# First matrix of each expert in two loads of 4 MB, rows of 32 KB for a partition

**Profile.** The page is one execution under the profiler, slowest core; times in us unless marked ns, Lnnn a source line. Parts: engine busy times, 40 slices in busy tenths (PEclk is TensorE's granted clock), DMA queues, the critical chain, the costliest instruction groups (busy, mean ns, idle before and its releaser), DMA issues.

```text
span 1223.1 us, 17916 instructions
## 1 busy us (share of the span) xinstructions
PE 1121.2 (92%) x7120; PEld 552.1 (45%) x7121; DVE 388.2 (32%) x781; ACT 258.6 (21%) x382; POOL 126.3 (10%) x108
## 2 busy tenths in 40 slices
PE   7999898996999999999998999899999999999896
PEld 7978887983334333333333333334333333333332
DVE  7987956336212111211111111112111212111113
ACT  7654435445101001100000000001100111000002
POOL 7442234442000000000000000000000000000000
PEclk9999999998999999999999999999999999999999
DMA  7553334975999999999999999999999999999994
GB/s 263 174 152 105 107 111 151 408 239 210 411 429 428 428 429 428 428 429 429 428 429 428 428 429 428 429 429 429 429 429 429 428 429 428 429 429 429 429 429 198
DMA packets 49262, 444.15 MB, mean 363 GB/s; under 512 B 5664, under 2 KB 5712, under 8 KB 24400
## 3 DMA queue, kind: packets, MB, share of 16 engines
q1 hardware_dynamic: 48704, 441.64, 87.6%
q0 software_dynamic: 528, 2.10, 0.7%
HBM read 442.67 MB, written 1.05 MB: 363 GB/s over the span
## 4 chain that ended last, share of the span: by engine, by line
DMA 50%; PE 41%; DVE 6%; ACT 1%; issue 1%; SPq 0%; DVEq 0%; ACTq 0%
DMA expert_ring<-in_w_dram 50%; PE ps L1641 16%; PE ps L1327 12%; PE ps L1664 5%; PE ps L1673 1%; PE ps L1626 1%; PE ps L1424 1%; DVE w_lo L842 1%; PE ps L1516 1%; PE ps L1541 1%; DVE expert_ring L957 1%; DVE odd_down L996 0%; DVE expert_ring L943 0%; DVE expert_ring L958 0%; DVE expert_ring L968 0%
## 5 line engine op out<-in xcount | busy, mean ns | idle before, releaser
L1641 PE MATMUL ps<-expert_ring,front_ring 128*64 128x512 f32 x2048 | 458.6, 598 | 60.1 <-DMA expert_ring<-in_w_dram 55.6
L1641 PEld LDWEIGHTS ps<-expert_ring,front_ring 128*64 128x64 f32 x2048 | 139.6, 137 | 356.3 <-issue 245.3
L1272 DVE TENSOR_SCALAR front_ring<-ps 128x512 f32<-128x512 f32 x32 | 22.1, 692 | 430.2 <-PE ps L1584 430.2
L501 POOL TENSOR_TENSOR w_lo<-front_ring,w_hi 128x512 fp32r<-128x512 f32 x68 | 103.7, 1530 | 152.5 <-ACT w_hi L564 152.4
L800 ACT ACTIVATE front_ring<-front_ring 128x512 f32<-128x512 f32 x32 | 20.1, 629 | 466.6 <-DVE front_ring L1272 466.6
L1664 PE MATMUL ps<-expert_ring,front_ring 128*64 128x512 f32 x512 | 113.4, 595 | 2.1
L1664 PE MATMUL ps<-odd_down,front_ring 128*64 128x512 f32 x512 | 113.4, 595 | 0.9
L1286 DVE CAST front_ring<-bias_rows 128x64 bf16 x32 | 6.2, 195 | 248.8 <-PE ps L1664 248.8
L564 ACT ACTIVATE w_hi<-front_ring 128x1024 fp32r<-128x1024 f32 x68 | 71.2, 1054 | 46.4 <-PE ps L1327 45.1
L1664 PEld LDWEIGHTS ps<-expert_ring,front_ring 128*64 128x64 f32 x512 | 36.5, 137 | 69.6 <-issue 69.6
L1664 PEld LDWEIGHTS ps<-odd_down,front_ring 128*64 128x64 f32 x512 | 35.3, 137 | 69.6 <-issue 64.0
(11 more groups left out here) (249 smaller groups left out, 1138.5 us busy)
## 6 DMA issues: line engine op xcount, KB each, us to landing
expert_ring<-in_w_dram SPq DMA_DIRECT2D x159, 2048.0 KB, 24.1
odd_down<-in_w_dram SPq DMA_DIRECT2D x32, 2048.0 KB, 23.1
front_ring<-in_w_in_dram SPq DMA_DIRECT2D x28, 512.0 KB, 4.3
front_ring<-in_wkv_x_dram SPq DMA_DIRECT2D x16, 512.0 KB, 3.8
front_ring<-in_w_out_dram SPq DMA_DIRECT2D x8, 512.0 KB, 3.8
front_ring<-in_wq_x_dram SPq DMA_DIRECT2D x8, 512.0 KB, 4.9
front_ring<-in_wo_x_dram SPq DMA_DIRECT2D x8, 512.0 KB, 8.7
h<-in_x_dram SPq DMA_DIRECT2D x2, 512.0 KB, 3.7
```

Source lines behind the costliest of these rows:

```text
L501: nc.gpsimd.tensor_tensor(*weight_lo(w, 1), ALU.subtract).then_inc(lo_ready[1], 1)
L1272: nc.vector.tensor_scalar_min(as_banks(glu), h_pair[:, :, :, 0], LIMIT).then_inc(glu_ready, 1)
L1641: last = nc.tensor.matmul(ps[64 * j:64 * j + 64, 4 + c, :], src[:, k, :], expert_ring[:, k, j * 1024 + c * GW:j * 1024 + (c + 1) * GW], st ...
```

**Timings so far.**

- median of 3 runs: 1227.33 us
- profiled execution, its own time: 1224.79 us
- its span: 1223.1 us
- TensorE busy: 1121.2 us, 92% of the span
- VectorE, ScalarE, GpSimd busy: 388.2, 258.6, 126.3 us
- moved: 444.15 MB in 49262 packets, mean 363 GB/s
- chain that ended last: DMA 50%, PE 41%, DVE 6%
- granted TensorE clock: 0.994

**Task.**

```python
def moe_ffn(xn, w_router, b_router, w1, b1, w2, b2):
    logits = (xt @ w_router).astype(jnp.float32) + b_router.astype(jnp.float32)
    top_v, top_i = lax.top_k(logits, TOP_K)          # 4 of 32 experts for a token
    gates = jax.nn.softmax(top_v, axis=-1)
...
    def expert_block(args):
        xb, e = args
        hcat = xb @ w1[e] + b1[e]                    # 1024 -> 2048
        glu = jnp.minimum(hcat[:, 0::2], SWIGLU_LIMIT)
        lin = jnp.clip(hcat[:, 1::2], -SWIGLU_LIMIT, SWIGLU_LIMIT)
        act = glu * jax.nn.sigmoid(SWIGLU_ALPHA * glu) * (lin + 1.0)
        return act @ w2[e] + b2[e]                   # 1024 -> 1024
...
    out = jnp.zeros((T, D), jnp.float32).at[row_tok].add(ys.astype(jnp.float32) * row_g[:, None])
```

**Modification.** A load of `w1` takes 512 rows in place of 256: a partition gets four successive rows, 32 KB, and an expert has two such loads in place of four. A load waits until four slots are free, and an up unit until the load of its half has landed. Expert 1's first slice still goes ahead to `hn`; the three others of its half follow in one load. The gather and the gain take every fourth column in place of every second.

```diff
-        moe_rows = pbuf[0:KC // 2, P:3 * P]
+        moe_rows = pbuf[0:KC // 4, P:5 * P]
...
-            sp.dma_start(moe_rows, ln_moe_g[0].rearrange("(u n) -> u n", n=2 * P)).then_inc(small_loaded, 16)
+            sp.dma_start(moe_rows, ln_moe_g[0].rearrange("(u n) -> u n", n=4 * P)).then_inc(small_loaded, 16)
 
             def load_up(e, u):
 
-                sp.dma_start(expert_ring[:, 2 * u:2 * u + 2, :].rearrange("p u n -> p (u n)"),
-                             w1[0, e, u * 2 * P:(u + 1) * 2 * P, :].rearrange("(p a) n -> p (a n)", a=2)
+                sp.dma_start(expert_ring[:, 4 * u:4 * u + 4, :].rearrange("p u n -> p (u n)"),
+                             w1[0, e, u * 4 * P:(u + 1) * 4 * P, :].rearrange("(p a) n -> p (a n)", a=4)
                              ).then_inc(expert_loaded[u], 16)
...
-                if 0 <= ahead < 8 and ahead % 2 == 1:
-                    load_up(0, ahead // 2)
+                if 0 <= ahead < 8 and ahead % 4 == 3:
+                    load_up(0, ahead // 4)
...
             sp.dma_start(hn[:, :, :].rearrange("p t d -> p (t d)"),
-                         w1[0, 1, 0:2 * P, :].rearrange("(p a) n -> p a n", a=2)[:, 0, :]).then_inc(early_loaded, 16)
-            sp.wait_ge(up_used, 2)
-            sp.dma_start(expert_ring[:, 1, :], w1[0, 1, 0:2 * P, :].rearrange("(p a) n -> p a n", a=2)[:, 1, :]
+                         w1[0, 1, 0:4 * P, :].rearrange("(p a) n -> p a n", a=4)[:, 0, :]).then_inc(early_loaded, 16)
+            sp.wait_ge(up_used, 4)
+            sp.dma_start(expert_ring[:, 1:4, :], w1[0, 1, 0:4 * P, :].rearrange("(p a) n -> p a n", a=4)[:, 1:4, :]
                          ).then_inc(early_loaded, 16)
-            for u in range(1, 4):
-                sp.wait_ge(up_used, 2 * u + 2)
-                load_up(1, u)
+            sp.wait_ge(up_used, 8)
+            load_up(1, 1)
...
                     if matrix == "w1":
-                        for u in range(4):
-                            sp.wait_ge(up_used, pair * 16 + (8 * (1 + odd) + 2 * u + 2))
+                        for u in range(2):
+                            sp.wait_ge(up_used, pair * 16 + (8 * (1 + odd) + 4 * u + 4))
                             load_up(e, u)
...
-            nc.vector.tensor_copy(moe_cols[:, :].rearrange("p (u a) -> p a u", a=2),
-                                  ps[:, 0, 64:64 + KC].rearrange("p (a u) -> p a u", a=2))
+            nc.vector.tensor_copy(moe_cols[:, :].rearrange("p (u a) -> p a u", a=4),
+                                  ps[:, 0, 64:64 + KC].rearrange("p (a u) -> p a u", a=4))
...
-            for a in range(2):
-                nc.tensor.transpose(ps[:, 0, 64 + 4 * a:64 + 4 * a + 4], moe_rows[:, a:a + 2 * P - 1:2],
-                                    ident[0:KC // 2, 0:KC // 2])
+            for a in range(4):
+                nc.tensor.transpose(ps[:, 0, 64 + 2 * a:64 + 2 * a + 2], moe_rows[:, a:a + 4 * P - 3:4],
+                                    ident[0:KC // 4, 0:KC // 4])
...
-                            first = (c // 2) * 2 * P + c % 2
+                            first = (c // 4) * 4 * P + c % 4
                             last = nc.tensor.matmul(ps[:, 6, c * SLOTS:(c + 1) * SLOTS],
-                                                    part[:, t, first:first + 2 * P - 1:2], pick[:, t, :],
+                                                    part[:, t, first:first + 4 * P - 3:4], pick[:, t, :],
                                                     start=(n == 0), stop=(n == 5))
...
             def wait_up_unit(e, k):
-                pe.wait_ge(expert_loaded[k // 2], e * 16 + 16)
+                pe.wait_ge(expert_loaded[k // 4], e * 16 + 16)
```

**Estimate beforehand.** Transfers were taken to set the pace: 1227.3 us, plus 6.7 us lost at start and end, minus 4 us from the quicker rate, gave 1230.0 us. The range was 1225 to 1234.5 us.

**Outcome.** New time over old: 1.0091, so slower.

The change makes the kernel slower: 1236.84 us (median of 5 runs, 1234.93 to 1240.87) against 1225.6 us (median of 5, 1224.9 to 1228.09), a ratio of 1.0091 with a 95% interval of 1.0071 to 1.0111. The profiled execution spans 1234.4 us where the one before spans 1223.1 us, 11.3 us more.

The account below looks back on a forecast made before the run.

Parts of the forecast that it names:

- What bounds the kernel: Where the change acts: transfers set the pace at 429 GB/s, so the stream's start, rate and work after the last landing count.
- The rate: Full stream of loads, 905 us: longer rows with half as many row packets give 0.4%, a gain of 4 us.
- The strongest rival that it named: Stream of loads: rate gain of 1.2%, 11 us, if a packet's fixed cost is large, 1223 us; faster had chance 0.2.
- a ceiling of 435 GB/s: Transfer rate: upper limit cited from the Trainium skill, which the prediction said no run here shows.
- The start: Loads of experts 1 and 2: 2.4 us for 1 MB less behind the stream, 0.6 us for expert 2's later first load.
- The stage ahead of the loop: Work before the loop over the experts: the prediction's sum has no term for it.
- The end: After the last landing: TensorE has 32 products instead of 16 before the bias, a loss of 3.65 us.
- Gather and order of rows: Gather from every fourth column, priced at nothing together with two extra turns; no term for the order of rows.

**Why the prediction had the right direction and missed the size.**

The prediction was a loss of 2.7 us, with a range up to 1234.5 us; measured were 11.2 us and 1236.8 us. The main cause is the coarser step: a load that takes four slots waits until TensorE has freed four, and TensorE waits until all 4 MB have landed, so at three places the stream of loads runs dry or its last landing leaves more to do. Back in steps of two slots and 2 MB everywhere, with the order of rows and the gather of the change, the kernel took 1227.0 us against 1226.0 us before the change. With those steps only at the three places and in the stage ahead of the loop it took 1221.7 us, 15 us less than the changed kernel and 4 us less than the kernel before.

The two waits do not cost in the same places. With the wait for four slots kept, but each 4 MB sent as two loads of 2 MB that can be used one by one, the kernel took 1232.5 us: the gap at the start of the loop stayed, and the gap where the order of loads changes and the longer tail went. So the start is lost for the most part to the wait for slots, the tail to the wait for the landing, and the gap in the middle takes both.

Profile against profile the 11.3 us are made up as follows. The last part of `w1` lands 6.1 us later (1202.4 against 1196.3 us), and from there to the end it takes 32.0 in place of 26.8 us, 5.2 us more. In the 6.1 us, bytes not moved count as time at 429 GB/s: (379 - 303) x 40 us = 3.0 MB from 300 to 340 us, 7.1 us; 0.4 us in the 80 us behind them; 433 against 301 GB/s for 10 us where the order of loads changes, 3.1 us. Against them stands the quicker stream: from one expert's last landing to the next it takes 29.21 us (1143.99 to 1173.20 us, when TensorE starts on what has landed) in place of 29.36 us, 4.5 us over 30 of them. 7.1 + 0.4 + 3.1 - 4.5 = 6.1.

- **What bounds the kernel.** The prediction said that the stream of loads sets the pace, so that its start, its rate and the work behind the last landing decide. That is right; what it did not see is that the stream can also stop in the middle.
- **The rate.** It put the gain of 32 KB rows at 0.4% of 905 us of full stream, 3.6 us, and rounded that to 4 (from 305.0 us to the last landing at 1196.3 us it is 891 us, which changes nothing). The size came out: an expert takes 0.15 us less, 0.5% or 4.5 us. The working did not, so this was luck. 416 against 429 GB/s is 3% on a packet of 2 KB and 0.4% on one of 16 KB; half as many packets give back half of that, for two thirds of the bytes, so its own rows give 0.13%, 1.2 us. In the traces a packet of 16 KB has a median of 613 ns and one of 32 KB 1215 ns, 11 ns less than two short ones: the fixed cost is larger than the 2 KB rows suggested. The strongest rival that it named, a gain of 1.2%, did not come, and no row led to that figure. The prediction cited the Trainium skill, DMA: Bandwidth & Descriptors, section "Where 436 GB/s comes from", for a ceiling of 435 GB/s. Over long stretches the traces agree: the highest rate from 420 to 600 us in any run was 432 GB/s, though single stretches of 10 us read up to 439 GB/s and shorter ones more.
- **The start, put at 3.0 us.** This is the first step that failed: it measured 7.5 us (7.1 and 0.4). The 1 MB that goes out later was counted, 2.4 us, and with the 1.2 us of the stage ahead of the loop that makes the 3.6 us that the traces show up to 335 us. But expert 2's first load was taken to wait for two more slices from TensorE at its old pace, to 332.9 us, and priced at 0.6 us. It went out at 339.5 us. TensorE had started expert 1 3.8 us late, 1.2 us of it from the stage ahead of the loop, 2.45 us of idle time and 0.2 us of the gather, and then ran at the half clock for some 6 us, which cost 3.0 us. With coarse steps a late TensorE is a late load, and the stream stood nearly still from 336 to 340 us: 125 against 429 GB/s from 335 to 340 us, 3.5 us. With only this place back in the old steps the time went from 1236.8 to 1231.3 us.
- **The stage ahead of the loop.** It was priced at nothing. A weight piece of 512 KB issued behind the first 4 MB load took 9.2 us to land and then stood in the chain, which ran on TensorE there before; this stage ended 1.2 us later. No run undid this alone, and the figure is that of one pair of traces.
- **Where the order of loads changes.** The prediction left this out, and it measured 3.1 us. Before it, two loads of `w2` go ahead of each `w1` and cover its waits; at the change two first matrices follow each other with nothing between. Either the next expert's loads in steps of two slots or landings of 2 MB closed the gap. With only this place in steps of two slots and 2 MB the kernel took 1232.9 us.
- **The end, put at 3.65 us.** The mechanism was right, 32 products in place of 16 behind the last landing, and the term too small: 5.2 us. TensorE idles 2.26 us for the last landing, and the first three microseconds of those products run at a granted clock of 0.50; the 32 products take 8.71 us where 7.3 us were forecast. The slower gather behind them adds 0.2 us. Whether the clock is down there differs from run to run: with only the gap in the middle closed, TensorE idled 0.75 us and the same 32 products took 7.09 us. With the last expert's half in two loads the kernel took 1233.8 us.
- **Gather and order of rows, priced at nothing.** Right to within the measurement: with only these left of the change, the ratio to the kernel before was 1.0009 (0.9996 to 1.0022), and the kernel of 1221.7 us has them too.

Without the quicker stream the losses add up to 7.5 + 3.1 + 5.2 = 15.8 us. One place at a time gave back 5.5, 4.0 and 3.1 us, and all of them with the stage ahead of the loop 15.1 us. By the intervals of the runs each of the three single gains is only good to about 3 us; the traces are the better evidence for them.

What is not settled: why TensorE waits 2.25 to 3.47 us ahead of expert 1 with the coarse start and 1.0 to 1.1 us with the fine one. The profile names no releaser. It isn't the length of the packets, since it was 2.33 us with 16 KB packets and coarse steps, and 2.25 and 2.27 us with 32 KB packets. The profile has transfers of the kind `instruction` in this stretch in every trace; that they are what TensorE waits for wasn't tried.

**What to carry to other kernels.**

Here the longer loads were quicker on the wire (29.21 in place of 29.36 us for an expert) but also a coarser step: the wait for free room and the wait for the landing both grow, and where the next matrix goes over the one in use, a place without other loads to cover those waits can become a gap. Look for those places (first use, any change in the order of loads, the last load) and keep the steps small there; the long rows can stay elsewhere, as the run of 1221.7 us shows. When a change lets an engine wait a little longer, price what the clock and the loads that it releases do afterwards, not the wait alone.

**What the runs showed of the hardware.**

TensorE's granted clock was 0.50 after an idle time of 2.26 us and stayed at 1.00 after one of 0.64 us, in the same run, the changed kernel. The timeline has the idle times, and windows (stretch, length, busy time by engine, granted clock, DMA share, GB/s) the clock right behind two of them:

```profile
1143.99 8.78 PE L1640 MATMUL ps<-expert_ring,front_ring 128*64 128x512 f32 x32 [2.27 <-DMA expert_ring<-in_w_dram]
...
1173.20 7.09 PE L1640 MATMUL ps<-expert_ring,front_ring 128*64 128x512 f32 x32 [0.64 <-DMA expert_ring<-in_w_dram]
...
1202.41 8.71 PE L1640 MATMUL ps<-expert_ring,front_ring 128*64 128x512 f32 x32 [2.26 <-DMA expert_ring<-in_w_dram]
```

```profile
1173.20:1175.00 1.80, 1.80 (x10) 0.66 (x12) 0.00 (x0) 0.00 (x0) 0.00 (x0) 1.00 1.00 428
1202.40:1204.00 1.60, 1.58 (x4) 0.53 (x6) 0.00 (x0) 0.00 (x0) 0.00 (x0) 0.50 1.10 471
```

In the kernel before, waits of 1.24 us in the same place left the clock at 1.00. The Trainium skill, TensorE: Matmul & The Clock Gate, section "Part 1: The HAM clock gate (the "warmup" mystery)", says that the clock is halved or released by how busy the engine has been of late; the traces agree, with 0.50 and 1.00 as the only levels that a stretch held.

Loading TensorE with every fourth bf16 column in place of every second takes longer: a load of 128 x 128 has a mean of 118 ns after and 99 ns before.
